# States as the stationary operand, and one product over 128 partitions per state update, in an RWKV sample recurrence

## The edit

The products with the old states move to the first phase: each state is the stationary operand (64x64) and the sequence's own eight tokens of both vectors are the moving one (64x16), so no mask is needed and `Am` is gone. The results come out transposed (value by token), ScalarE copies them to `fromS`, and the second phase brings them into `pr` and `py` with two products per head against the identity. `to_states` becomes one product over 128 partitions: tokens' `b_tok` and `Sa` in the lower 64, `k_tok` and `Sv` in the upper 64, which three transfers in the first phase bring there.

```diff
--- before.py
+++ after.py
@@ -2730,7 +2730,12 @@
         LB = ph.sb("LB", [NS, RH, 2, NS])
         LK = ph.sb("LK", [NS, RH, 2, NS])
         XT = ph.sb("XT", [NS, RH, NS])
+        fromS = ph.sb("fromS", [P, KD, 2, NS])
+        bm_hi = ph.sb("bm_hi", [P, NB])
         with Phase(nc, name + "f") as pf:
+            pst = pf.ps("pst", [P, KD, 2, NS])
+            st_mm = pf.sem("st_mm")
+            up_in = pf.sem("up_in")
             X = pf.sb("X", [NS, RH, NS])
             Lo = pf.sb("Lo", [NS, RH, NS])
             Wb = pf.sb("Wb", [NS, RH, NS])
@@ -2749,6 +2754,13 @@
             px, pxt = (pg[:, 2 * k:2 * k + 2, :, :, :].rearrange("p b j x t -> p (b j x) t") for k in range(2))
 
             with engines(nc) as block:
+                @block.sync
+                def _(sp):
+                    sp.dma_start(b_tok[NS:P, i, :], k_tok[0:m, i, :]).then_inc(up_in, 16)
+                    sp.dma_start(v_tok[NS:P, i, :], v_tok[0:m, i, :]).then_inc(up_in, 16)
+                    sp.dma_start(bm_hi[NS:P, :], c["bmask"][0:m, :]).then_inc(up_in, 16)
+                    sp.wait_ge(up_in, 48)
+
                 @block.tensor
                 def _(pe):
                     def products(left, done):
@@ -2762,6 +2774,14 @@
                         last = pe.matmul(pah[:, hh, :], AR[p0:p0 + 64, ct, 0, t], bh[p0:p0 + 64, ct, t],
                                          start=True, stop=True)
                     last.then_inc(gl_mm, 1)
+                    for ct in range(KD):
+                        for b in range(NB):
+                            for p0 in (0, 64):
+                                last = pe.matmul(pst[p0:p0 + 64, ct, :, DS * b:DS * b + DS], STs[p0:p0 + 64, ct, b, :],
+                                                 AR[p0:p0 + 64, ct, :, t0 + DS * b:t0 + DS * b + DS],
+                                                 start=True, stop=True)
+                                if ct == KD - 1 and b == NB - 1:
+                                    last.then_inc(st_mm, 1)
                     pe.wait_ge(lb_done, 1)
                     products(kh, gk_mm)
                     pe.wait_ge(x0_done, 1)
@@ -2783,6 +2803,9 @@
 
                 @block.scalar
                 def _(act):
+                    act.wait_ge(st_mm, 2)
+                    for q in range(2):
+                        act.activation(fromS[:, 4 * q:4 * q + 4, :, :], pst[:, 4 * q:4 * q + 4, :, :], ACT.Copy)
                     for l in range(NL):
                         act.wait_ge(w_mm, l + 1)
                         if l:
@@ -2830,13 +2853,11 @@
         with Phase(nc, name + "b") as pb:
             rhs = pb.sb("rhs", [NS, 2, 4, HD])
             SA = pb.sb("SA", [NS, 2, 4, HD])
-            Am = pb.sb("Am", [P, 3, 2, NB, NS])
-            Sa = pb.sb("Sa", [NS, 2, NB, HD])
-            Sv = pb.sb("Sv", [NS, 2, NB, HD])
+            Sav = pb.sb("Sav", [P, 2, NB, HD])
             pr = pb.ps("pr", [NS, 2, 2, 4, HD])
             py = pb.ps("py", [NS, 2, 512])
             pz = pb.ps("pz", [P, 4, 512])
-            am_done, hs_mm = pb.sem("am_done"), pb.sem("hs_mm")
+            hs_mm = pb.sem("hs_mm")
             r_mm, r_done, sa_mm, sa_done = pb.sem("r_mm"), pb.sem("r_done"), pb.sem("sa_mm"), pb.sem("sa_done")
             y_mm, y_done, z_mm, z_done = pb.sem("y_mm"), pb.sem("y_done"), pb.sem("z_mm"), pb.sem("z_done")
             as_done, vs_done = pb.sem("as_done"), pb.sem("vs_done")
@@ -2861,19 +2882,13 @@
                             pe.wait_ge(y_done, u - 1)
                         for j in range(4):
                             ct, p0, h, hh = head(u, j)
-                            hs = 4 * u + j
-                            pe.wait_ge(am_done, hs + 1)
-                            for b in range(NB):
-                                pe.matmul(pr[:, u % 2, 0, j, :], Am[p0:p0 + 64, hs % 3, 0, b, :],
-                                          STs[p0:p0 + 64, ct, b, :], start=(j == 0 and b == 0), stop=False,
-                                          skip_group_check=True)
-                            for b in range(NB):
-                                last = pe.matmul(py[:, u % 2, j * HD:(j + 1) * HD], Am[p0:p0 + 64, hs % 3, 1, b, :],
-                                                 STs[p0:p0 + 64, ct, b, :], start=(j == 0 and b == 0), stop=False,
-                                                 skip_group_check=True)
-                            last.then_inc(hs_mm, 1)
-
-                        pe.wait_ge(hs_mm, 4 * u + 4)
+                            eye = ident[p0:p0 + 64, p0:p0 + 64]
+                            pe.matmul(pr[:, u % 2, 0, j, :], fromS[p0:p0 + 64, ct, 0, :], eye, start=(j == 0), stop=False,
+                                      skip_group_check=True)
+                            last = pe.matmul(py[:, u % 2, j * HD:(j + 1) * HD], fromS[p0:p0 + 64, ct, 1, :], eye,
+                                             start=(j == 0), stop=False, skip_group_check=True)
+                        last.then_inc(hs_mm, 1)
+                        pe.wait_ge(hs_mm, u + 1)
                         for x in range(2):
                             for j in range(4):
                                 ct, p0, h, hh = head(u, j)
@@ -2903,10 +2918,8 @@
                                 pe.wait_ge(z_done, hs - 3)
                             pe.wait_ge(as_done, hs + 1)
                             pe.wait_ge(vs_done, hs + 1)
-                            pe.matmul(pz[p0:p0 + 64, hs % 4, :], b_tok[0:m, i, h * HD:(h + 1) * HD], Sa[:, hs % 2, :, :],
-                                      start=True, stop=False)
-                            pe.matmul(pz[p0:p0 + 64, hs % 4, :], k_tok[0:m, i, h * HD:(h + 1) * HD], Sv[:, hs % 2, :, :],
-                                      start=False, stop=True).then_inc(z_mm, 1)
+                            pe.matmul(pz[p0:p0 + 64, hs % 4, :], b_tok[:, i, h * HD:(h + 1) * HD], Sav[:, hs % 2, :, :],
+                                      start=True, stop=True).then_inc(z_mm, 1)
 
                     for u in range(nu):
                         from_states(u)
@@ -2917,29 +2930,15 @@
 
                 @block.gpsimd
                 def _(pool):
-                    def spread_tokens(u):
-                        for j in range(4):
-                            ct, p0, h, hh = head(u, j)
-                            hs = 4 * u + j
-                            if hs >= 3:
-                                pool.wait_ge(hs_mm, hs - 2)
-                            for x in range(2):
-                                last = pool.tensor_tensor(Am[p0:p0 + 64, hs % 3, x, :, :],
-                                                          bc(AR[p0:p0 + 64, ct, x:x + 1, t], [64, NB, NS]),
-                                                          c["fmask"][p0:p0 + 64, :, :], ALU.mult)
-                            last.then_inc(am_done, 1)
-
-                    spread_tokens(0)
                     for u in range(nu):
-                        if u + 1 < nu:
-                            spread_tokens(u + 1)
                         for j in range(4):
                             h = head(u, j)[2]
                             hs = 4 * u + j
                             if hs >= 2:
                                 pool.wait_ge(z_mm, hs - 1)
-                            pool.tensor_tensor(Sv[:, hs % 2, :, :], bc(v_tok[0:m, i:i + 1, h * HD:(h + 1) * HD], [m, NB, HD]),
-                                               bc(c["bmask"][0:m, :, None], [m, NB, HD]), ALU.mult).then_inc(vs_done, 1)
+                            pool.tensor_tensor(Sav[NS:P, hs % 2, :, :],
+                                               bc(v_tok[NS:P, i:i + 1, h * HD:(h + 1) * HD], [m, NB, HD]),
+                                               bc(bm_hi[NS:P, :, None], [m, NB, HD]), ALU.mult).then_inc(vs_done, 1)
 
                 @block.scalar
                 def _(act):
@@ -2967,7 +2966,7 @@
                         hs = 4 * u + j
                         if hs >= 2:
                             dve.wait_ge(z_mm, hs - 1)
-                        dve.tensor_tensor(Sa[:, hs % 2, :, :], bc(SA[:, u % 2, j:j + 1, :], [m, NB, HD]),
+                        dve.tensor_tensor(Sav[0:NS, hs % 2, :, :], bc(SA[:, u % 2, j:j + 1, :], [m, NB, HD]),
                                           bc(c["bmask"][0:m, :, None], [m, NB, HD]), ALU.mult).then_inc(as_done, 1)
 
                     def advance(u, j):
```

## What the kernel has to compute

```python
DEC_BATCH = 8; DEC_SEQ = 8; RWKV_HEADS = 16; RWKV_HEAD = 64

def step(S, inp):                      # S: (batch, head, value, key)
    r_t, d_t, k_t, v_t, kk_t, a_t = inp
    sa = jnp.einsum('bhvk,bhk->bhv', S, -kk_t)
    S = S * d_t[:, :, None, :] + sa[..., None] * (kk_t * a_t)[:, :, None, :] + v_t[..., None] * k_t[:, :, None, :]
    return S, jnp.einsum('bhvk,bhk->bhv', S, r_t)

S_fin, y = lax.scan(step, wkv.astype(f32), seq)
```

## The kernel as it stood

| | |
|---|---|
| time, median of 3 runs | 5568.41 us (5567.93 to 5584.46) |
| time of the profiled execution | 5593.84 us |
| its span | 5592.0 us |
| mean granted TensorE clock | 0.863 |
| PE busy | 4516.8 us (81%) |
| DVE busy | 3163.1 us (57%) |
| POOL busy | 2010.1 us (36%) |
| ACT busy | 985.4 us (18%) |

### Its profile

The page is one execution under the profiler, slowest core; times in us unless marked ns, Lnnn a source line. Parts: engine busy times, 40 slices in busy tenths (PEclk is TensorE's granted clock), DMA queues, the critical chain, the costliest instruction groups (busy, mean ns, idle before and its releaser), DMA issues. The chain is left out here.

```text
span 5592.0 us, 55069 instructions
## 1 busy us (share of the span) xinstructions
PE 4516.8 (81%) x19814; PEld 3265.5 (58%) x19814; DVE 3163.1 (57%) x6991; ACT 985.4 (18%) x1970; POOL 2010.1 (36%) x1580
## 2 busy tenths in 40 slices
PE   7988678928988888886886999785846988888887
PEld 5476456716655555554564888754634655555554
DVE  1324531798676777775128333234498666777775
ACT  0112310115111111111113222100104211111111
POOL 0000310120666666661004333131021466666663
PEclk9975779969999999998897888657878999999998
DMA  2320122103999999995110000102203799999998
GB/s 86 87 67 1 32 81 83 50 18 115 383 409 409 409 409 409 409 408 192 41 57 8 1 1 1 35 8 68 88 9 93 289 406 409 409 409 409 409 409 319
DMA packets 426495, 1109.48 MB, mean 198 GB/s; under 512 B 71628, under 2 KB 178861, under 8 KB 425766
## 3 DMA queue, kind: packets, MB, share of 16 engines
q0 software_dynamic: 184320, 671.17, 30.3%
q1 hardware_dynamic: 241910, 434.85, 22.1%
HBM read 1062.95 MB, written 46.08 MB: 198 GB/s over the span
## 5 line engine op out<-in xcount | busy, mean ns | idle before, releaser
L617 POOL DMA_INDIRECT gg_ug<-in_peer_u,g_idx x320 | 405.3, 1266 | 381.0 <-DVE gg_act_in L725 311.3
L617 POOL DMA_INDIRECT fg_ug<-in_peer_u,f_idx x320 | 388.6, 1214 | 362.8 <-DVE fg_act_in L725 296.3
L863 PE MATMUL gg_hid<-g_hT,gg_uT 128*128 128x256 f32 x2048 | 494.2, 397 | 0.0
L863 PE MATMUL fg_hid<-f_hT,fg_uT 128*128 128x256 f32 x2048 | 487.4, 393 | 0.0
L743 DVE SCALAR_TENSOR_TENSOR fg_xacc<-fg_vg,fg_wgt,fg_xacc 128x1024 f32<-128x1024 f32 x320 | 411.7, 1286 | 127.7 <-DMA fg_vg<-in_peer_v,f_idx 118.2
L872 PE MATMUL fg_out<-fg_dv,fg_gl 128*128 128x512 f32 x1024 | 465.7, 598 | 16.2 <-DVE fg_gl L713 16.0
L743 DVE SCALAR_TENSOR_TENSOR gg_xacc<-gg_vg,gg_wgt,gg_xacc 128x1024 f32<-128x1024 f32 x320 | 411.6, 1286 | 102.6 <-DMA gg_vg<-in_peer_v,g_idx 93.5
L872 PE MATMUL gg_out<-gg_dv,gg_gl 128*128 128x512 f32 x1024 | 462.2, 594 | 7.0 <-DVE gg_gl L713 6.9
L725 DVE CUSTOM_DVE_ANT_0 fg_ug<-fg_ug,fg_px 128x1024 f32<-128x1024 f32 x320 | 391.4, 1226 | 104.2 <-DMA fg_ug<-in_peer_u,f_idx 103.0
L624 POOL DMA_INDIRECT fg_vg<-in_peer_v,f_idx x320 | 372.5, 1164 | 197.7 <-DVE fg_xacc L743 127.6
L863 PEld LDWEIGHTS gg_hid<-g_hT,gg_uT 128*128 128x128 f32 x2048 | 402.9, 202 | 55.7 <-issue 0.5
(11 more groups left out here) (593 smaller groups left out, 7489.1 us busy)
## 6 DMA issues: line engine op xcount, KB each, us to landing
fg_du<-in_peer_u SPq DMA_DIRECT2D x128, 512.0 KB, 9.0
fg_dv<-in_peer_v SPq DMA_DIRECT2D x128, 512.0 KB, 6.8
gg_du<-in_peer_u SPq DMA_DIRECT2D x128, 512.0 KB, 9.0
gg_dv<-in_peer_v SPq DMA_DIRECT2D x128, 512.0 KB, 6.8
awg_wt<-in_mix_w_out SPq DMA_DIRECT2D x4, 2048.0 KB, 7.6
fs_wt<-in_peer_w_q SPq DMA_DIRECT2D x8, 1024.0 KB, 5.7
scratch_gates<-fg_late SPq DMA_DIRECT2D x32, 256.0 KB, 2.6
fg_gates<-scratch_gates SPq DMA_DIRECT2D x16, 512.0 KB, 9.0
```

The lines of the kernel that those rows point to most:

```text
L617: pool.indirect_dma_start(out=ug[:, n % NSLOT, :], out_offset=None, in_=u_rows, in_offset=bass.IndirectOffsetOnAxis(ap=index(n), axis=0)). ...
L863: last = pe.matmul(hid[:, b % 2, 0:DTOK], uT[:, b % 2, k, :], hT[:, k, DT0:DT0 + DTOK], start=(k == 0), stop=(k == KD - 1))
```

## Forecast, written ahead of the run

The prediction took TensorE to bound the changed stretch before the change, with VectorE pacing the updates after it. From 5568 us it took off 70 for the second phase and added 27 for state products: 5525 us, range 5505 to 5545.

## Timing with the edit

Run time went down by 1.1%.

The changed kernel took 5515.11 us, median of 6 runs (5500.87 to 5534.3), against 5576.43 us for the kernel before (5566.6 to 5599.02, 6 runs): a ratio of 0.9886, 95% interval 0.9864 to 0.9908, that is 64 us less (51 to 76); the medians lie 61 us apart.

The account below looks back on a forecast made before the run.

Parts of the forecast that it names:

- That TensorE limits the second phase before the change: Second phase of the sample recurrence, before the change: TensorE is the limit, busy 123.3 of 132 us at granted clock 0.50.
- That VectorE sets the pace of the merged update: State updates in the second phase: with one product of 1.7 us per head, VectorE's three steps, 2.5 us, set the pace.
- That the three transfers lie beside the path: First phase: the transfers, like ScalarE's copies and GpSimd's halves, were to lie beside the path; no time was counted for them.
- The layout by unit: Second phase: some 15 us per unit where one took 33; with the first unit's head about 62 us, 70 us less.
- the cost of the 128 state products: First phase, ahead of the second set of products: 256 passes at 0.1 us, 27 us, all counted on the path.
- if the load of the weights hid behind the products: State products in the first phase: 14 us in place of 27, at 0.053 us a pass.
- a drain of 0.31 us at each pass: State passes switching array halves: 79 us against 70 saved, ending at 5577 us; chance of slower 0.02.
- The sum: Whole kernel: 5568 us less 70 in the second phase plus 27 for the state products, 5525 us.

## Afterwards

### Why the prediction was right, and where a step missed

**The main cause.** The time fell by 64 us (51 to 76) because the second phase of the sample recurrence, which TensorE had filled (123 of 132 us busy), lost a net 75 us of TensorE's products: 256 masked 64-column products, 55 us, gave way to 32 with the identity, 7 us, and 32 update products of 1.7 us to 16. The first phase gained 128 state products, 13.8 us. In the traces the phase fell from 133.0 to 62.2 us and the first phase rose from 39.5 to 51.4, 58.9 us in all. With the new reads alone the two phases took 134.2 us in place of 172.5, 38.3 less, and the whole kernel 5551.88 us; with the merged update alone they took 155.4, 17.1 less, and the kernel 5559.42 us, both beside 5578.92 us. The reads made about two thirds of the gain.

**That TensorE limits the second phase before the change** was right: products taken away there came off the end nearly one for one, 50.3 us for a net 47.8 us of products in the kernel with the new reads alone. (There TensorE also began at once, where it had waited 3.1 us for GpSimd's first masked copies.)

**That VectorE sets the pace of the merged update** was right. Sixteen products fewer are 27.3 us, but this part alone gave 17.1 us. TensorE waited 11.0 us for VectorE before the merged products, where it had waited for nothing. Leaving out one of VectorE's three steps, 13.1 us of them, shortened the second phase of the changed kernel by 17.4 us: 13.3 in the stretches in which VectorE works through an update, and 4.1 in TensorE's stretches between them, at a higher clock. That the three transfers lie beside the path was right as well: with them the first phase took 39.4 us in place of 39.5 when the merged update was made alone.

**The layout by unit**, four times some 15 us and a short head, gave 70 us less in the second phase; measured are 70.8. A full unit was a little longer than laid out: the update products of the first three units began at 3629.3, 3645.1 and 3661.0 us, 15.8 us apart against 15.2. The last began 11.1 us after the third, at 3672.1. Most of that difference is that TensorE has no further unit to read there, which took 3.9 us in the unit before (3641.2 to 3645.1); the rest, about 0.8 us, goes with a solve at a granted clock of 0.96 (3669 to 3672 us), whose two groups of eight passes took 0.68 us each in place of 1.11. The forecast had left the clock at 0.50 throughout. Full units 0.6 us longer than laid out and a shorter last one give nearly the same total. That it came within 0.8 us is luck, since the same phase took 65.8 us in another execution.

**The step that missed is the cost of the 128 state products.** The forecast took about 0.1 us a pass, half of what a 128x128 weight with two moving columns had taken, and 27 us for all (0.105 a pass). It named 14 us as the price if the load of the weights hid behind the products, but did not tie this to the order and left it out of the sum. Measured are 13.8 us for 256 passes, 0.053 us each. The mechanism behind the guess was incomplete: it scaled a weight by its size and did not ask which half of the array each pass uses. The change alternates between them. With all products of the lower half ahead of those of the upper, and nothing else changed, the same passes took 27.1 us and the first phase 64.3 us instead of 51.4. That order has the price that was assumed; alternation halves it. (The lower half is partitions 0 to 63 of the operands and of the result, the upper 64 to 127.) The Trainium skill, in "TensorEngine Tiling (Array Packing)", section Key Properties, says that different tiles can execute weight loads and matmuls in parallel; the trace agrees, with 13.8 us against 27.1. The forecast named the alternation only as a danger, a drain of 0.31 us at each pass that would have made 79 us; it was the opposite.

**The sum.** The first phase rose by 11.9 us, less than the 13.8 us of the products, because before the change TensorE reached the first inverse product 6.1 us after it began the second set of products (3592.3 to 3598.4 us), waiting for VectorE's X, and afterwards 5.2 us (3589.6 to 3594.9), with X long done; the rest was idle time and overlap at the joint. With 14 in place of 27 the forecast would have been 5512 us from the same start. It gave 5525, in the range of 5505 to 5545; the measured median was 5515.11 us. The time was forecast better than the change: 43 us less were forecast, and 64 (51 to 76) were measured. 15 us of the difference are the first phase, which rose by 11.9 in place of 27; the rest is no larger than the interval. That the forecast time lay only 10 us off is in part luck, since the kernel before measured 5576.43 us in six runs, 8 us above the 5568 from which the sum began.

### What to carry to other kernels

When sequences share one tile of tokens, make the per-sequence state the stationary operand and stream only that sequence's own tokens. Here the masked copy of the tokens was the stationary operand, seven eighths of it zero, and the 64-column state the moving one, once for each of the two results: 256 products, 55 us. With the state stationary one product serves both results, 128 products, 27.1 us with the halves in turn; alternating them made it 13.8 us. To these come 7 us of products with the identity, which bring the results into place. Put neighbouring products on different halves of the array when both sides use 64 partitions: with 16 moving columns this alone was 13.8 against 27.1 us for 256 passes. When two accumulated products over 64 partitions become one over 128, expect the engine that feeds and empties them to set the pace, and count its steps per product before counting the product saved: of 27.3 us, 17.1 arrived.

### What the runs showed of the hardware

- **A pass with 16 moving columns costs no less than one with 64 on the same half.** With the halves in turn the 64x16 passes took 27.1 us for 256, 0.106 each; the masked 64x64 passes before took 1.7 us for 16, 0.107 each. The 16-column passes became cheaper only when they alternated; whether 64-column passes would too was not run.
- **The granted clock rose in some of the kernels.** Over the second phase its mean was 0.50 before and with the new reads alone, 0.57 with the merged update alone, 0.60 after the change and 0.78 without the scaling. In the changed kernel the mean is made of stretches at 0.50 (1.2 GHz) and at 1.00 (2.4 GHz); in three of the latter, from 3632.5, 3649.5 and 3669.5 us, TensorE was busy 0.10, 1.04 and 0.55 of 2.0 us each and otherwise waited for VectorE. The kernels in which the clock rose are those whose update is one product over 128 partitions; what made it rise is not shown.
- **VectorE's steps are lengthened by GpSimd's.** Scaling a state, both inputs in SBUF, took 0.68 us alone and 0.92 beside a GpSimd instruction, and spreading a head's vector took up to 1.52 us; adding the product, one input in PSUM, took 0.67 to 0.69 every time. "SBUF — State Buffer" of the Trainium skill, section Who interferes with whom, says that a VectorE instruction with two SBUF inputs contends with a GpSimd instruction that reads SBUF, and one with at most one such input, outside the two-port modes, does not; the trace agrees, 0.92 and 1.52 us against a steady 0.68. Since VectorE now sets the pace of the updates, this lies on the path, where before it did not.
